# A hybrid decoder layer: last group's attention results turned on TensorE, later x loads, other early work, shorter Newton steps

**Trace summary.** One profiled execution on the slowest core, in us unless ns is written; L12 is line 12 of the kernel. 1 busy time (PEld: TensorE's weight loads), 2 busy tenths in 40 slices (PEclk: granted clock), 3 DMA queues, 4 the chain that ended last, 5 costly groups with the idle time before them and its releaser, 6 DMA issues.

```text
span 783.9 us, 14647 instructions; the slowest of 8 cores (779.5 to 783.9 us)
## 1 busy us (share of the span) xinstructions
PE 748.3 (95%) x4746; PEld 376.7 (48%) x4746; DVE 469.7 (60%) x697; ACT 389.7 (50%) x631; POOL 281.0 (36%) x309
## 2 busy tenths in 40 slices
PE   2899899999999999999999999999999999999996
PEld 1375444556565665444444444444444444444443
DVE  4766766635455446677788772232778778772223
ACT  6466443578788997454554451111454444441111
POOL 1442452220334445366664562100334444331000
PEclk9999999999999999999999999999999999999998
DMA  8999982117349567949897657163444444001321
GB/s 261 321 270 234 167 164 72 42 30 129 102 107 209 159 172 153 188 96 201 152 194 138 116 101 120 47 201 123 114 81 73 67 77 81 1 0 57 120 92 54
DMA packets 65098, 99.72 MB, mean 127 GB/s; under 512 B 38016, under 2 KB 43904, under 8 KB 64000
## 3 DMA queue, kind: packets, MB, share of 16 engines
q1 hardware_dynamic: 52336, 66.01, 31.1%
q0 software_dynamic: 12688, 32.77, 25.4%
HBM read 100.99 MB, written 16.78 MB: 150 GB/s over the span
## 4 chain that ended last, share of the span: by engine, by line
PE 88%; DVE 4%; issue 3%; ACT 2%; DMA 2%; POOL 1%; SPq 0%; DVEq 0%; ACTq 0%; POOLq 0%
PE ps L879 37%; PE ps L992 18%; PE ps L773 8%; PE ps L831 7%; PE ps L708 6%; PE ps L613 5%; PE ps L791 4%; PE ps L985 1%; PE ps L778 1%; DMA MEM<-MEM 1%; DVE MEM L524 1%; DVE MEM L620 1%; PE ps L736 1%; DMA MEM<-x 1%; DVE MEM L892 0%
## 5 line engine op out<-in xcount | busy, mean ns | idle before, releaser
L879 PE MATMUL ps<-MEM 128*128 128x512 bf16 x1408 | 306.2, 379 | 2.6 <-DVE MEM L840 1.1
L879 PEld LDWEIGHTS ps<-MEM 128*128 128x128 bf16 x1408 | 137.3, 98 | 168.6 <-issue 4.6
L889 ACT ACTIVATE MEM<-ps,MEM 128x1024 f32<-128x1024 f32 x88 | 106.1, 1206 | 140.0 <-PE ps L879 137.3
L787 ACT ACTIVATE MEM<-ps 128x512 bf16<-128x512 f32 (+1 forms) x320 | 147.8, 546 | 33.8 <-PE ps L773 14.0
L915 POOL TENSOR_TENSOR MEM<-MEM 128x1024 bf16<-128x1024 f32 x44 | 103.5, 2352 | 124.4 <-DVE MEM L902 81.3
L892 DVE SCALAR_TENSOR_TENSOR MEM<-ps,MEM 128x1023 f32<-128x1023 f32 x88 | 112.8, 1282 | 51.3 <-ACT MEM L889 50.8
L992 PE MATMUL ps<-MEM 128*128 128x512 bf16 x660 | 142.8, 379 | 0.0
L895 DVE SCALAR_TENSOR_TENSOR MEM<-ps,MEM 128x1022 f32<-128x1022 f32 x88 | 112.6, 1281 | 8.0
L773 PE MATMUL ps<-MEM 72*128 72x512 bf16 (+1 forms) x320 | 101.5, 348 | 4.3 <-DMA MEM<-MEM 2.1
L992 PEld LDWEIGHTS ps<-MEM 128*128 128x128 bf16 x660 | 64.6, 98 | 77.8
L546 POOL TENSOR_SCALAR MEM<-MEM 128x1 f32<-128x1 f32 x63 | 12.1, 192 | 196.6 <-ACT MEM L997 118.8
(11 more groups left out here) (94 smaller groups left out, 604.4 us busy)
## 6 DMA issues: line engine op xcount, KB each, us to landing
MEM<-w_up_r POOLq DMA_DIRECT2D x44, 512.0 KB, 5.9
MEM<-x SPq DMA_DIRECT2D x32, 512.0 KB, 5.9
x1s<-MEM SPq DMA_DIRECT2D x16, 512.0 KB, 5.1
MEM<-x1s SPq DMA_DIRECT2D x16, 512.0 KB, 4.6
out<-MEM SPq DMA_DIRECT2D x15, 512.0 KB, 2.6
MEM<-w_down POOLq DMA_DIRECT2D x22, 256.0 KB, 7.5
MEM<-w_qk SPq DMA_DIRECT2D x4, 1024.0 KB, 14.8
MEM<-w_vu SPq DMA_DIRECT2D x4, 1024.0 KB, 19.6
```

What stands on the lines that cost most here:

```text
L787: op("act", lambda e, c0=c0, u=u, p=p: e.activation(out=PT[p][:, c0:512], in_=bk[u.ids[0]][:, c0:512], func=AF.Exp, scale=SCALE), rd=u.b, ...
L879: mm = op("pe", lambda e, c=c, half=half, pr=pr, ws=ws, tb=tb: e.matmul(bk[pr.ids[tb]], lhsT=wu[ws][:, c, half * 128:(half + 1) * 128], rh ...
L889: op("act", lambda e, pr=pr, ch=ch, ts=ts: e.activation(out=tA[ts], in_=ps(pr)[:, :], func=AF.Identity, scale=cwb[:, ch, 2:3], bias=cwb[:, ...
```

**Starting point.**

| what | value |
|---|---|
| time, median of 3 runs | 785.96 us (785.31 to 786.47) |
| time of the profiled execution | 785.43 us |
| span of its slowest core (7) | 783.9 us |
| spans of cores 0, 5, 7 | 780.3, 783.8, 783.9 us |
| TensorE (PE) busy, share of the span | 748.3 us, 95% |
| VectorE (DVE), ScalarE (ACT), GpSimd (POOL) busy | 469.7, 389.7, 281.0 us |
| 8 to 18 us, core 7: PE busy, DMA share | 4.04 us, 0.98 |
| 18 to 25 us, core 7: PE busy, DMA share | 6.83 us, 0.97 |
| 25 to 38 us, core 7: PE, DVE, ACT busy, DMA share | 10.31, 12.38, 7.14 us, 1.01 |
| 82 to 100 us, core 7: PE busy, granted clock | 15.93 us, 0.91 |
| 82 to 100 us, core 0: PE busy, granted clock | 17.40 us, 1.00 |
| 303 to 312 and 312 to 340 us, core 7: PE busy | 8.13 and 26.29 us |
| PE's wait for DMA moves before L773, cores 0, 5, 7 | 0.5, 2.3, 2.1 us |

**Task.**

```python
h = rmsnorm(x, norm_mix_pre)
proj = h @ w_in                          # q | k | v | u, 512 columns each
q, k = rope(q), rope(k)
y_attn = moba_attention(q, k, v)         # causal inside the own block of 256 keys,
                                         # and the 3 past blocks with the largest q . mean(k)
y_pool = pool_mixer(u, w_pool, b_pool, pool_scale)   # trailing means over 2/4/8/16 tokens
x = x + rmsnorm(concat(y_attn, y_pool) @ w_out, norm_mix_post)
h = rmsnorm(x, norm_ffn_pre)
a = causal_depthwise_conv3(h @ w_up) + conv_b        # 2 * 2816 columns
x = x + rmsnorm((silu(gate) * val) @ w_down, norm_ffn_post)
```

**Modification.** Seven things change together. (1) 88 matmuls of 256 columns on a zeroed tile are added, with the lowest priority, so that the scheduler puts them where it sees TensorE idle. (2) The scheduler's cost of a weight cast on VectorE goes up to 0.45 us, so it gives more of them to ScalarE, and its DMA rates are set anew. (3) For the last group (G = 3) the attention results are turned by TensorE transposes and a copy instead of a DMA transpose. (4) The x loads of group 3 wait for the q and k moves of group 1. (5) The first two up-projection units wait for `sec1` of tile 7, and within a unit the second bank's first matmul stays behind the first bank's. (6) The six w_up buffers are assigned to memory in another order. (7) A Newton step on VectorE has two dependent operations in place of three.

```diff
+WARM = 88
+PE_Y = 3
...
-            occ = 0.068 + n / k + dict(ptr=0.12, acc=0.2).get(kind, 0.0)
+            occ = 0.45 if kind == "cast" else 0.068 + n / k + dict(ptr=0.12, acc=0.2).get(kind, 0.0)
...
-                rate = self.CAST if o["cast"] else self.RATE * (0.7 if t < 3.0 else 1.0)
+                rate = self.CAST if o["cast"] else self.RATE * (0.8 if t < 3.0 else 0.95)
+                if e == "sp" and 31.0 < line[e] < 52.0:
+                    rate *= 0.78
...
-                    line[e] = max(line[e], t + (1.2 if t > 3.0 else 3.0)) + o["nbytes"] / (rate * (0.6 if busy else 1.0))
+                    line[e] = max(line[e], t + (1.2 if t > 3.0 else 2.2)) + o["nbytes"] / (rate * (0.6 if busy else 1.0))
...
-        wu = [b16v(a, 1024).rearrange("p (c n) -> p c n", c=8) for a in (aPL, aPL + 1024, aQT, aQT + 1024, aPT, aPT + 1024)]
+        wu = [b16v(a, 1024).rearrange("p (c n) -> p c n", c=8) for a in (aQT, aQT + 1024, aPL, aPL + 1024, aPT, aPT + 1024)]
...
+        zt, wk = stg[0][0], buf("stg0_0")
+        op("dve", lambda e: e.memset(f32v(aST, 256), 0.0), wr=[wk], n=256)
+        warm = Use(ALL8)
+        for i in range(WARM):
+            o = op("pe", lambda e: e.matmul(bk[warm.ids[0]][:, 0:256], lhsT=zt[:, 0:128], rhs=zt[:, 0:256], start=True, stop=True),
+                   rd=[wk], **W(i == 0, warm.b[0]))
+            o["prio"], o["alts"]["pe"] = 9000000 + i, (o["alts"]["pe"][0], 0.15, 0.11)
...
-                    256, dict(dve="x2", act="sb"), rd=[sb, buf("gcol")], **W(first, db))
+                    256, dict(dve="cast", act="sb"), rd=[sb, buf("gcol")], **W(first, db))
...
                     if r == 1:
-                        dma("sp", "yt%d" % k, [(HY[:, h // 2, G * 512:(G + 1) * 512].rearrange("p (q n) -> p q n", q=4),
-                                                yb[k].rearrange("p q n -> p (q n)"))],
-                            rd=[ybb], wp=[yT_b[G]], nbytes=131072, turn=True)
+                        if G < PE_Y:
+                            dma("sp", "yt%d" % k, [(HY[:, h // 2, G * 512:(G + 1) * 512].rearrange("p (q n) -> p q n", q=4),
+                                                    yb[k].rearrange("p q n -> p (q n)"))],
+                                rd=[ybb], wp=[yT_b[G]], nbytes=131072, turn=True)
+                            continue
+                        tu = Use([(3,), (2,), (1,), (0,)])
+                        for qb in range(4):
+                            op("pe", lambda e, qb=qb, k=k, tu=tu: e.transpose(
+                                out=bkh[tu.ids[0]][:, qb * 128:qb * 128 + 128], in_=yb[k][:, qb, :], identity=ident),
+                               rd=[ybb, buf("cst")], n=128, slack=0.3, **W(qb == 0, tu.b[0]))
+                        dst = HY[:, h // 2, G * 512:(G + 1) * 512]
...
+                        sc.either(dict(act=lambda e, dst=dst, src=src: e.copy(out=dst, in_=src()),
+                                       dve=lambda e, dst=dst, src=src: e.tensor_copy(out=dst, in_=src())),
+                                  512, dict(dve="x2"), rd=tu.b, wp=[yT_b[G]])
...
+            sec_mm[tt] = mm
...
-                               deps=unit + (last_exp if 4 <= u < 8 else []) if c == tb == 0 else (),
+                               deps=unit + (last_exp if 4 <= u < 8 else []) + ([sec_mm[7]] if u < 2 else []) if c == tb == 0 else ([lead] if c == 0 else ()),
...
-                    op("dve", lambda e, i=i, a=a, n=n: e.tensor_tensor(out=n1[:, a:a + n], in0=srcs[i][0](),
-                                                                       in1=g_fpost[:, a:a + n], op=ALU.mult),
+                    op("dve", lambda e, i=i, a=a, n=n: e.scalar_tensor_tensor(
+                        out=n1[:, a:a + n], in0=srcs[i][0](), scalar=-0.125, in1=g_fpost[:, a:a + n], op0=ALU.mult, op1=ALU.mult),
...
-            for _ in range(3):
-                op("dve", lambda e: e.tensor_tensor(out=t, in0=y, in1=y, op=ALU.mult), wr=[cb], n=1)
-                op("dve", lambda e: e.scalar_tensor_tensor(out=w_, in0=t, scalar=-0.5, in1=v, op0=ALU.mult, op1=ALU.mult),
+            for k in range(3):
+                vk = v if k == 0 else T(5 + k)
+                if k:
+                    op("dve", lambda e, vk=vk, k=k: e.tensor_scalar(out=vk, in0=v, scalar1=0.25 ** k, scalar2=None, op0=ALU.mult),
+                       rd=parts, wr=[buf("vk%d" % k)], n=1)
+                op("dve", lambda e, vk=vk: e.scalar_tensor_tensor(out=t, in0=y, scalar=y, in1=vk, op0=ALU.mult, op1=ALU.mult),
+                   rd=[buf("vk%d" % k)] if k else [], wr=[cb], n=1)
+                op("dve", lambda e: e.scalar_tensor_tensor(out=y, in0=t, scalar=3.0, in1=y, op0=ALU.subtract, op1=ALU.mult),
                    wr=[cb], n=1)
-                op("dve", lambda e: e.scalar_tensor_tensor(out=y, in0=w_, scalar=1.5, in1=y, op0=ALU.add, op1=ALU.mult),
-                   wr=[cb], n=1)
...
             for tt in range(4 * G, 4 * G + 4):
-                load_x(tt, bulk)
+                load_x(tt, bulk if G < 3 else move1)
...
         qk_all(1)
+        move1 = union(["QT1_1", "KT1_1"])
...
-        wu_alias[0] = union(["poolc"])
-        wu_alias[1] = union(["ur%d" % i for i in range(5)])
+        wu_alias[2] = union(["poolc"])
+        wu_alias[3] = union(["ur%d" % i for i in range(5)] + ["df0", "df1"])
...
-        wu_alias[2] = wu_alias[3] = q_al[0]
+        wu_alias[0] = wu_alias[1] = q_al[0]
```

More of the change, by code:

```diff
@@ L812, in attn, with src @@
                     if r == 1:
-                        dma("sp", "yt%d" % k, [(HY[:, h // 2, G * 512:(G + 1) * 512].rearrange("p (q n) -> p q n", q=4),
-                                                yb[k].rearrange("p q n -> p (q n)"))],
-                            rd=[ybb], wp=[yT_b[G]], nbytes=131072, turn=True)
+                        if G < PE_Y:
[9 more added lines that the diff above has]
+                        dst = HY[:, h // 2, G * 512:(G + 1) * 512]
+                        def src(tu=tu):
+                            return bkh[tu.ids[0]][:, 0:512]
+                        sc.either(dict(act=lambda e, dst=dst, src=src: e.copy(out=dst, in_=src()),
+                                       dve=lambda e, dst=dst, src=src: e.tensor_copy(out=dst, in_=src())),
+                                  512, dict(dve="x2"), rd=tu.b, wp=[yT_b[G]])
         x1w = [None] * NT
@@ L824, in build @@
         last_sec = []
+        sec_mm = {}
         def sec1(tt):
@@ L876, in up_section @@
                     ch = p + NPAIR * half
+                    lead = None
                     for c in range(8):
@@ L883, in up_section @@
                                rd=[buf("wu%d" % ws)] + hT2_b[8 * g + 4 * tb:8 * g + 4 * tb + 4],
-                               deps=unit + (last_exp if 4 <= u < 8 else []) if c == tb == 0 else (),
+                               deps=unit + (last_exp if 4 <= u < 8 else []) + ([sec_mm[7]] if u < 2 else []) if c == tb == 0 else ([lead] if c == 0 else ()),
                                **W(c == 0, pr.b[tb]))
                             first = first or mm
+                            lead = mm if c == tb == 0 else lead
                     unit = [mm]
@@ L945, in last_tile @@
                 if i < 2:
-                    op("dve", lambda e, i=i, a=a, n=n: e.tensor_tensor(out=n1[:, a:a + n], in0=srcs[i][0](),
-                                                                       in1=g_fpost[:, a:a + n], op=ALU.mult),
+                    op("dve", lambda e, i=i, a=a, n=n: e.scalar_tensor_tensor(
+                        out=n1[:, a:a + n], in0=srcs[i][0](), scalar=-0.125, in1=g_fpost[:, a:a + n], op0=ALU.mult, op1=ALU.mult),
                        rd=[srcs[i][1], buf("g3")], wr=[nb[i]], n=n)
             v, I32 = T(2), mybir.dt.int32
-            y, t, w_ = T(4), T(5), T(6)
+            y, t = T(4), T(5)
             cb = buf("newton")
@@ L955, in last_tile @@
                                                 op0=ALU.mult, op1=ALU.add), wr=[cb], n=1)
-            for _ in range(3):
-                op("dve", lambda e: e.tensor_tensor(out=t, in0=y, in1=y, op=ALU.mult), wr=[cb], n=1)
-                op("dve", lambda e: e.scalar_tensor_tensor(out=w_, in0=t, scalar=-0.5, in1=v, op0=ALU.mult, op1=ALU.mult),
+            for k in range(3):
[6 more added lines that the diff above has]
+                op("dve", lambda e: e.scalar_tensor_tensor(out=y, in0=t, scalar=3.0, in1=y, op0=ALU.subtract, op1=ALU.mult),
                    wr=[cb], n=1)
-                op("dve", lambda e: e.scalar_tensor_tensor(out=y, in0=w_, scalar=1.5, in1=y, op0=ALU.add, op1=ALU.mult),
-                   wr=[cb], n=1)
-            op("dve", lambda e: e.tensor_tensor(out=n1[:, 896:1024], in0=srcs[2][0](), in1=g_fpost[:, 896:1024], op=ALU.mult),
+            op("dve", lambda e: e.scalar_tensor_tensor(out=n1[:, 896:1024], in0=srcs[2][0](), scalar=-0.125,
+                                                       in1=g_fpost[:, 896:1024], op0=ALU.mult, op1=ALU.mult),
```

**Effect.** The kernel now needs 0.51% less time.

The changed kernel takes 782.56 us (median of 5 runs, 781.92 to 783.42) against 785.96 us; the ratio is 0.9949, 95% interval 0.9925 to 0.9972. Its profiled execution took 783.42 us, with a span of 781.9 us on the slowest core, again core 7.

The account below looks back on a forecast made before the run. TensorE was taken to run the channel sub-layer without a gap from 382 to 766 us, untouched by the change; gains elsewhere of 1.5 + 2 + 0.5 + 0.6 = 4.6 us gave 781.4 us, range 778.0 to 785.0.

Parts of the forecast that it names:

- the start: First 100 us: zero matmuls raise TensorE's level early, up to 2.7 us; with casts and weight transfers behind, counted 1.5 us.
- the hand-over: Attention to channel sub-layer, around 305 to 345 us: TensorE gains 0.9 us of transposes, waits of 2.6 may shrink; net 0.5.
- group 3's x loads: Attention of group 1: moving the 512 KB loads behind the small q/k moves returns about 2 us on the slowest cores.
- the tail: End of the kernel: three steps of three dependent operations become two each, 0.6 us, all on the end's path.
- strongest way to slower: Late group 3 norms and projections starve TensorE, or zero matmuls delay first projections by 3 us: 788 us; slower 0.12.

**Why the prediction was right, and which of its terms were not.**

The forecast was 781.4 us, from a gain of 4.6; measured were 782.56 us and a gain of 3.4. That the sum held is in part luck: the start gave 1.4 us and the hand-over 1.7 more than forecast, and group 3's x loads, forecast as a gain of 2, went with an attention stage 2.1 longer. The experiments told below were made with copies of both kernels that have plain DMA copies in place of every DMA transpose; this moved no stage outside attention by more than 0.2 us.

**The main cause.** Two stretches became shorter on nearly all cores: the start up to the first attention matmul, from 49.9 to 47.0 us in the median core, and the hand-over from the last attention matmul to the first down-projection, from 167.8 to 165.6 us (168.4 before on one core). The shorter Newton steps of the tail add 0.6 us. That is 5.7 us; about 2 of them are given back inside attention, whose stage grows from 251.1 to 253.2 us in the median core, and from 254.1 to 257.7 on the slowest. The span of the median core falls by 3.3 us and that of the slowest core of the profiled executions by 2.0; the timed gain is 3.4.

**The start (forecast 1.5 us, measured 2.9).** The forecast was that 88 matmuls on zeros bring TensorE to its faster level early, worth up to 2.7 us on the first block of projections and cut to 1.5 by casts and weight transfers. That reason was half right. The zero matmuls do raise the level early (eight transposes take 0.61 us, and 1.01 on every core with the zero matmuls alone taken out), but without them the attention started only 0.7 to 0.8 us later. The first block of projections does not set that start by itself: where it took 7.07 us attention started at 46.2, 49.6 and 47.0 us, where the granted clock fell again and it took 8.75 to 9.57, at 46.4 to 47.4. The casts that go from VectorE to ScalarE got no price of their own. With the scheduler's old cast cost put back VectorE had 33 casts instead of 21, and attention started 3.5 us later, at 50.7 us. Those 3.5 us are not the price of this step alone, since the kernel before had 27 and the order of other work changed along. VectorE was 12.38 of 13 us busy at 25 to 38 us in the profile before: the row that carries this term was there, and it was priced too low. How the rest of the 2.9 us divides between the casts, the scheduler's new DMA rates and its order is not shown.

**Group 3's x loads (forecast a gain of 2 us on the slowest cores; in the changed kernel a loss).** This step failed. The forecast was that loads held back behind the small q and k moves free attention of group 1 from its wait for moved rows. That wait did go (2.1 us on core 7 to none), but a new one came in another place: the loads now start at 99.84 us, when the last move has landed, and the projections of group 3 wait up to 4.1 us for what follows from them. On core 7 the gain shows first, with TensorE busy for 18.00 of the 18 us from 82 to 100 us instead of 15.93, at a granted clock of 1.00 instead of 0.91; then more is lost, with 11.91 of the 16 us from 100 to 116 us instead of 16.00, at 0.89 instead of 1.00. With the loads put back to their old place in the changed kernel, the attention stage fell from 255.0 to 250.8 us and the time from 782.8 to 779.1. Holding the loads back alone in the kernel before shortened the stage, from 253.6 to 250.7 us, though not the time (ratio 0.9988, against 0.9977 without it). So the wait was read rightly for the kernel before, and the error was to carry its price into the changed kernel, whose other parts remove that wait by themselves, which of them is not shown: with the loads put back early it appeared on none of the 8 cores, so that holding them back there only cost time. The prediction had named late projections of group 3 as its strongest way to slower; that is the effect that was found, at a part of the price given.

**The hand-over (forecast 0.5 us, measured 2.2).** The direction was right, the size too small, and the path not named. The sum set 0.9 us for sixteen transposes against waits of 2.6 us, and with a net gain of 0.5 left 1.2 us of those waits in place, without a reason. TensorE's waits before the up-projection fell from 2.6 to 0.3 us instead, and it was 41.70 of the 42 us from 303 to 345 busy instead of 39.42. These waits did not end at the DMA transposes but at passes of VectorE. What the turning on TensorE changed is the scheduler's order: the first output projection of the last group starts at 311.27 us instead of 329.47, between up-projection units, and the waits went with that. Turning the last group's results on TensorE alone, in the kernel before, brought that projection to 313.75 us, the waits to 0.7 and the stretch from 167.8 to 166.2 us, but no gain in time (ratio 0.9996). Taking only that away from the changed kernel made the stretch 172.6 us, with the output projection waiting 3.2 to 8.8 us for its rows, and the kernel 8.8 us slower. The Trainium skill, "TensorE: Matmul & The Clock Gate", section "Part 4: PE-mode transpose", says that such a transpose ends in PSUM and needs a copy behind it; the trace agrees, with four transposes in 0.39 us and a copy of 0.42 us on VectorE or 0.61 on ScalarE, and this copy did not show as a wait of TensorE.

**The tail (forecast 0.6 us, measured 0.6).** Right, mechanism and size: three steps of 0.59 instead of 0.81 us.

**What to carry to other kernels.**

A wait that ends last before a change is a price for that kernel only: when another part of the change moves the work before it, read the wait again before the remedy is kept, since a transfer held back to let a small one through can itself become what the next stage waits for. A short piece of work on the busy engine (four transposes in 0.39 us) can be cheaper than a transfer that costs that engine no time: here no wait ended at the transfer, but without it the scheduler could place the next stage 18 us earlier, and waits on another engine went. Cutting the spans of all cores at a few instructions gives stages of which the later ones agree within tenths of a microsecond on nearly all cores (the start and attention don't), and shows gains that cancel in the total.

**What the hardware showed that was not expected.**

Behind the zero matmuls the granted clock stayed at 1.00 on cores 0, 1, 2 and 6 and fell to the lower level on 3, 4, 5 and 7, in one execution of one kernel. The idle time before the first projection was 2.67, 2.49, 2.54 and 2.21 us on the former and 2.31, 2.96, 2.58 and 1.83 us on the latter, so its length does not tell which; the first 32 matmuls took 7.07 us on cores 0, 1 and 6 (8.28 on core 2), 8.75 on cores 3, 5 and 7 and 9.57 on core 4. In the copied form of the changed kernel it fell on seven of the 8 cores. Before the change the record showed 1.00 in that stretch on all cores while those matmuls took 8.48 to 10.75 us: there the record alone does not show the lower level, and the matmuls do, with 6 or 7 of them in 2 us on core 7 at first and 11 later.

Replacing every DMA transpose by plain copies of the same bytes left the stretch to the down-projection at 167.8 us in the kernel before and at 165.6 in the changed one. And the last 128 KB move that held back the x loads took 6.63 us to its landing, longer than the 5.47 us of the 512 KB load behind it; that it stood behind another 512 KB load may be the reason, which no run shows.
